# A projection finished ahead of the value products, and its bank emptied in the same step

## The edit

TensorE finishes the projection of tile t before the value products of tile t-1, where the eighth contraction tile stood behind the transposes of query and key. ScalarE empties the bank at the end of the same step, behind its copy of the transposed query and key and ahead of the mean square and the weight splits; only the layer's very first copy of a turn stays at the start of its step. The gate projection of the last turn is copied in the same place. `projected` and `copy_projection` are as before.

```diff
                     if t < TILES:
-                        project(following or GATES, t, range(4, 7))
+                        project(following or GATES, t, range(4, KT))
                     if last:
                         values(*last)
                     if t < TILES and projected(turn, following, t):
                         transpose_qk(*projected(turn, following, t))
-                    if t < TILES:
-                        project(following or GATES, t, range(7, KT))
...
                     done = t < TILES and projected(turn, following, t)
-                    if done:
+                    if t == 0 and turn.is_first():
                         copy_projection(*done)
-                    if not following and 1 <= t <= TILES:
-                        copy_gates(t - 1)
                     if t == 0:
                         split_high(following or GATES, range(4, KT))
...
                     if done:
                         copy_qk(*done)
+                    if following:
+                        copy_projection(following, t)
+                    elif t < TILES:
+                        copy_gates(t)
                     if last and not last[0].fox:
                         mean_square(*last)
```

## The computation

```python
h = rms_norm(x, g_pre[l], NORM_EPS)
proj = jnp.einsum('bsd,dn->bsn', h, w_in[l])
qa, ka, va, fa, za, qb, kb, vb, zb, gates = jnp.split(proj, SPLIT_POINTS, axis=-1)
...
ya = fox_attention(...)                  # 8 heads of 64, causal, with a forget term
ya = merge_heads(ya) * jax.nn.silu(za)
...
yb = diff_attention(qd, kd, vd, lam)     # 4 heads: (softmax(q1 k1) - lam softmax(q2 k2)) v
yb = rms_norm(yb, g_subln[l], SUBLN_EPS) * (1.0 - lam_init)
yb = merge_heads(yb) * jax.nn.silu(zb)
```

## Baseline

| | |
|---|---|
| time, median of 3 | 2450.13 us |
| the profiled execution | 2451.77 us, span 2449.7 us |
| TensorE busy | 2296.2 us (94%) |
| VectorE busy | 1115.6 us (46%) |
| ScalarE busy | 886.0 us (36%) |
| the eight turns, 1465 to 2095 us | TensorE 599.25, VectorE 383.62, ScalarE 289.55 us busy of 630 |

### Its profile

The page is one execution under the profiler, slowest core; times in us unless marked ns, Lnnn a source line. Parts: engine busy times, 40 slices in busy tenths (PEclk is TensorE's granted clock), DMA queues, the critical chain, the costliest instruction groups (busy, mean ns, idle before and its releaser), DMA issues. The chain is left out here.

```text
span 2449.7 us, 33964 instructions
## 1 busy us (share of the span) xinstructions
PE 2296.2 (94%) x11898; PEld 1836.2 (75%) x11898; DVE 1115.6 (46%) x3122; ACT 886.0 (36%) x2276; POOL 202.7 (8%) x315
## 2 busy tenths in 40 slices
PE   6999999999979997999989799999999999799998
PEld 5888888888858877677767687767767676688876
DVE  4355264352552114445543335665665665533342
ACT  4142241340442113545542233544444444423232
POOL 1000000000000000122110000010010100101013
PEclk9999999999989999999999899999999999899999
DMA  4111111111144213011134401111011102334322
GB/s 140 37 52 52 67 46 62 43 60 36 49 165 164 78 64 117 9 50 50 50 115 133 163 9 50 59 42 43 25 43 59 43 12 72 113 89 120 96 95 86
DMA packets 125298, 175.10 MB, mean 71 GB/s; under 512 B 7576, under 2 KB 73176, under 8 KB 123616
## 3 DMA queue, kind: packets, MB, share of 16 engines
q1 hardware_dynamic: 119088, 157.39, 19.7%
q10 hardware_dynamic: 6064, 15.84, 1.7%
HBM read 143.79 MB, written 29.42 MB: 71 GB/s over the span
## 5 line engine op out<-in xcount | busy, mean ns | idle before, releaser
L91 PE MATMUL heads_p_ps<-ret_w_second_hi_sb,ret_hT_hi_sb 128*128 128x512 f32 x384 | 150.7, 392 | 0.8 <-DVE ret_w_second_lo_sb L515 0.8
L91 PE MATMUL heads_p_ps<-ret_w_second_lo_sb,ret_hT_hi_sb 128*128 128x512 f32 x384 | 149.7, 390 | 0.0
L91 PE MATMUL heads_p_ps<-ret_w_second_hi_sb,ret_hT_lo_sb 128*128 128x512 f32 x384 | 149.4, 389 | 0.0
L91 PE MATMUL att_proj_ps<-br_w_second_hi_sb,br_hT_hi_sb 128*128 128x512 f32 x272 | 117.4, 431 | 2.6 <-DVE br_w_second_lo_sb L2169 2.6
L91 PE MATMUL att_proj_ps<-br_w_second_lo_sb,br_hT_hi_sb 128*128 128x512 f32 x272 | 106.9, 393 | 0.0
L91 PE MATMUL att_proj_ps<-br_w_second_hi_sb,br_hT_lo_sb 128*128 128x512 f32 x272 | 106.7, 392 | 0.0
L2129 ACT ACTIVATE br_x_sb<-br_x_sb,att_max_neg_sb 128x256 f32<-128x256 f32 (+7 forms) x128 | 97.8, 767 | 14.0 <-DVE att_max_neg_sb L2342 13.7
L2608 ACT ACTIVATE mrg_yT_hi_sb<-br_y_raw_sb 128x1024 fp32r<-128x1024 f32 x32 | 33.9, 1060 | 142.3 <-PE mrg_b_ps L2539 119.7
L91 PEld LDWEIGHTS heads_p_ps<-ret_w_second_hi_sb,ret_hT_hi_sb 128*128 128x128 f32 x384 | 72.0, 188 | 17.3 <-issue 2.4
L91 PEld LDWEIGHTS heads_p_ps<-ret_w_second_lo_sb,ret_hT_hi_sb 128*128 128x128 f32 x384 | 72.1, 188 | 15.6
L91 PEld LDWEIGHTS heads_p_ps<-ret_w_second_hi_sb,ret_hT_lo_sb 128*128 128x128 f32 x384 | 72.1, 188 | 15.2
(11 more groups left out here) (471 smaller groups left out, 6508.6 us busy)
## 6 DMA issues: line engine op xcount, KB each, us to landing
early_w_kv_sb<-a_w_blocks SPq DMA_DIRECT2D x28, 1024.0 KB, 5.4
all_w_block_sb<-w_turns SPq DMA_DIRECT2D x12, 2048.0 KB, 9.2
br_y_raw_sb<-branch_yT_dram SPq DMA_DIRECT2D x32, 512.0 KB, 4.2
ret_o_dram<-early_x_rows_sb ACTq DMA_DIRECT2D x32, 256.0 KB, 2.4
all_w_block_sb<-swa_turns SPq DMA_DIRECT2D x4, 2048.0 KB, 9.5
ret_out_o_rows_sb<-ret_o_dram ACTq DMA_DIRECT2D x6, 1024.0 KB, 5.2
x_dram<-early_x_rows_sb SPq DMA_DIRECT2D x12, 512.0 KB, 3.1
heads_v_sb<-x SPq DMA_DIRECT2D x8, 512.0 KB, 4.3
```

The lines of the kernel that those rows point to most:

```text
L91: mm = pe.matmul(out, rows[a], w[b], start=(k == 0 and a + b == 0), stop=(k == KT - 1 and b == 1))
```

## On the chip

Slower: a run takes 0.58% more time than it did.

The changed kernel takes 2464.08 us (median of 7 runs, 2462.07 to 2466.97), the kernel before beside it 2450.16 us: a ratio of 1.0058, 95% interval 1.0048 to 1.0068. The change costs about 14 us. In the profiled executions the spans are 2462.1 and 2449.7 us; TensorE is busy for 602.73 us of the 654 from 1465 to 2119 us, where before it was 603.86 of 642. The same work stands in a longer stretch, and since TensorE was not busy for longer, slower products are not the main part of it.

A forecast was written before the change was run, and what follows sets the result against it. TensorE looked like the limit, with a serial VectorE and ScalarE chain holding the last step of differential turns. Losses of 3 x 0.6 + 4 x 0.5 + 8 x 0.4 = 7 us against 6.5 us won: 2450 us, range 2441 to 2457.

The forecast's parts named there:

- the saved waits would not reach the end: Third layer: of 15.4 us waiting for the projection's copy some 11 could go, most lost behind the differential turn's VectorE/ScalarE chain.
- The second half of the weights: Start of the turn after a differential one: this wait takes back the 1.27 us saved and ends 0.62 us later.
- The mean square behind two copies and later work of TensorE: Differential turns: copies of about 0.7 us and a later transpose ahead of it add up to 0.7 us in each of four.
- The won side: Third layer: about 45 x 0.1 us from fewer product changes plus 2 us from short waits at other tiles, 6.5 us.
- fewer changes between kinds of products: TensorE's steps: one change between kinds of products less per step, about 0.1 us in some 45 steps.
- the forget turns were read as bound by TensorE: Third layer's eight turns: TensorE looked like the limit; the serial VectorE and ScalarE chain was named only for differential turns.
- 0.4 us in the first steps: Steps of the first tiles: without the eighth product behind the transpose, some 0.4 us lost in each of eight turns.

## Looking back

### Why the prediction was wrong

The forecast was no change, 2450 us with a range up to 2457; the kernel took 2464.08 us beside 2450.16.

**The main cause.** The change puts off, by up to 1.9 us, work of ScalarE and VectorE on which TensorE waits at the changes of turn: the weight splits at the end of a forget turn, and in the first step behind a differential turn the value products and the mean square, while the projection asks for the eighth split instead of the seventh. With these places alone put right (ScalarE splits a forget turn's weights ahead of its copies; in the first step of a turn TensorE has its old order and ScalarE makes the mean square ahead of the copies), and everything else of the change kept (ScalarE's copies at the end of the step, TensorE's whole projection ahead of the value products in seven of eight steps), the kernel took 2447.88 us beside 2450.85. With only the forget turns' splits moved ahead of the copies it took 2457.43 us beside 2450.85. By the traces the late splits cost some 5 us, the first steps behind the three differential turns 3.9 us, and the second steps of the four differential turns 3.8 us.

**That the saved waits would not reach the end: right.** The waits for the projection's copy, 15.4 us in ten, fell to the 3.8 us of the layer's start, and the kernel gained nothing from it. In the last step of a differential turn VectorE's mix of tile 7 ended at 1618.52 us, and 1618.46 before. TensorE, ready sooner, waited 2.56 us for a copy of VectorE ahead of the value products and 0.52 us for the mix. With the three places put right these waits stayed and the kernel lost nothing, so TensorE's head start in that step was worth nothing.

**The second half of the weights: right in its size, too small in what follows.** The forecast put the wait for the eighth split instead of the seventh at 0.62 us; the products start 0.66 us later. But it set against it a wait of 1.27 us ahead of the first half, and that only became a wait ahead of the second (2.68 us instead of 0.85). And the step goes on: the last value products of the old turn come behind four contraction tiles instead of three, so that GpSimd's power, behind clamp and mean square, starts at 1632.41 us instead of 1630.52, and TensorE waits 0.68 us for the row that hangs on it. From the last mix of a differential turn to the third step of the next, VectorE lost 1.3 us where 0.6 was forecast. With TensorE's old order in the first step it lost 0.4 us in two of three, and with the mean square also ahead of the copies nothing; the one left held the lower clock in both runs.

**The mean square behind two copies and later work of TensorE: right, and somewhat small.** Up to 0.7 us was forecast for each of four turns, and 0.5 taken into the sum. In the second step of a differential turn, where VectorE's clamp comes late, the mean square started 4.83 us behind VectorE's reciprocal instead of 3.35, and VectorE came to the next tile 1.02, 1.04, 1.06 and 0.69 us later: 3.8 us in four turns where 2 were forecast. With TensorE's order put back and the copies left ahead of the mean square it lost 0.47 to 0.58 us there. In the later steps nothing was added: one mean square started at 1575.72 us instead of 1575.57 in a turn that had begun 0.93 us sooner, so it came 1.1 us later in its turn, which is what the second step had cost. It was late in the first step behind a differential turn too, which the forecast did not have.

**The won side: too large.** The forecast set 6.5 us won against the losses, 4.5 of them from fewer changes between kinds of products. By the starts of TensorE's score products the steps inside the turns won 2.1 us in all, 0.7 of them in the differential turns, where TensorE only got further ahead of VectorE.

**The step that failed: the forget turns were read as bound by TensorE, and their weight splits put at nothing.** The forecast had for them only a gain in changes between kinds of products and 0.4 us in the first steps. It looked at the weight splits of a differential turn, which stand behind the mean square before and after, and not at those of a forget turn, which stood straight behind the copy of the transposes. There they moved behind two more copies and later transposes, and VectorE's splits, logits and copy with them: TensorE waited 1.58 us at the end of each forget turn instead of 0.33. That is 4 x 1.25 = 5 us, and with the splits moved ahead of the copies the wait was gone and the kernel gained 7.6 us (about 4 to 11). The same reading was open before the change: VectorE's wait of 1.00 us for these splits stood in its timeline.

**Rivals that fell.** TensorE's order is not the only cause: with it put back the kernel still took 2457.12 us beside 2446.52. Nor is ScalarE's: with that put back it took 2462.65 us beside 2446.52, as much as the whole change costs. Either order alone is enough for a loss, and the two overlap. That they do so because both put off the same work is argued, not shown. The 0.7 us later value products of all steps are not it either: with them at their old place the kernel took 2465.06 us beside 2446.52.

**What stays open.** With the three places put right the second step of the differential turns still took VectorE 0.4 to 0.8 us longer than before, and the forget turns' ends were shorter than before, because their splits stood earlier than they ever had. So that run shows where the loss can be won back, not that each part of it was undone. The second step was not changed alone, and neither was the first step's mean square. At two forget changes TensorE's idle at the loop's back edge grew by 0.6 us; that was not tried apart either.

### What to carry to other kernels

Before a copy is moved ahead on an engine that works in order, list what stands behind it there, in every kind of step, and look in the other engines' timelines for who waits for that: copies of 0.53 us ahead of a split, behind transposes that came some 0.7 us later, cost TensorE 1.25 us in each of four steps. A wait that is seen on the busiest engine is worth its length only if nothing else reaches the same point at the same time; here VectorE's mix ended 0.08 us before TensorE got there. An engine that has got ahead of the chain it waits for shows a loss later than where it arose, so the steps are also timed on the engine that sets the pace. Work without a near deadline, here the split of the next turn's weights, goes into the time where its engine waits anyway.

### What the runs showed of the hardware

At the back edge of the loop over turns TensorE stands idle with no releaser in the profile ("issue"): 1.66 and 2.11 us before the change, 2.23 and 2.75 after it, where two short transposes and no longer three wide products come last before it. From the start of these transposes to the first score product it is 2.80 and 3.25 us before, 2.67 and 3.19 after: the stretch is no longer than it was, but the three products no longer fill a part of it. The Trainium skill, "Runtime: NRT & Kernel Launch", Instruction fetch mechanics, says that a taken branch to a page outside the current window of two pages has to fetch that page before execution goes on; the idle time is where that would put it, but no run here shows the fetch itself.

TensorE's clock fell behind some of these idle stretches and not behind others. After 2.75 us of idle at a back edge products of 512 columns started 0.43 us apart, at the level of 1.2 GHz, until the usual 0.23 us came back; after 2.11 us in the kernel before they started 0.23 us apart at once. The length of the idle does not tell which: the clock fell after 1.66 us in the kernel before (0.66 from 1700 to 1705 us) and stayed at 1.00 after 2.26 and 2.34 us with the three places put right. The step from the first score product of a differential turn to that of its second step, 10.40 and 10.41 us at the first change of turn before and after, took 11.81 us behind the 2.75 us of idle: 1.4 us that came and went between profiled executions of nearly the same program. A single trace is therefore compared change of turn by change of turn, and the sum is taken from the timed runs.
